# Two weight units as one moving operand of 512 columns in the projection of the other tiles

**Profiler page.** How to read it: one execution, slowest core, us unless ns; L and a number is a source line. 1 busy time by engine, 2 the same in 40 slices (tenths; PEclk the granted TensorE clock), 3 DMA queues, 4 the chain that set the end, 5 groups by cost and what they waited for, 6 DMA issues and landing times.

```text
span 451.3 us, 10257 instructions; the slowest of 8 cores (444.9 to 451.3 us)
## 1 busy us (share of the span) xinstructions
PE 432.4 (96%) x3346; PEld 412.0 (91%) x3351; DVE 282.0 (62%) x497; ACT 237.7 (53%) x468; POOL 204.4 (45%) x227
## 2 busy tenths in 40 slices
PE   5899999999999999899999999999899999999992
PEld 5899999988877699899999999999899999999992
DVE  1666875595433630472779654459679999977822
ACT  3754835654425432573265745547377777665520
POOL 0047437861000110061345593215469899967720
PEclk9699999999999999986999999999899999999997
DMA  7996656340000009994567653449997878783001
GB/s 167 319 241 202 248 204 238 125 182 1 1 1 1 1 4 296 329 318 171 188 197 269 200 188 105 176 163 302 335 359 268 277 272 279 260 280 118 2 1 52
DMA packets 16531, 82.81 MB, mean 183 GB/s; under 512 B 2912, under 2 KB 4592, under 8 KB 8160
## 3 DMA queue, kind: packets, MB, share of 16 engines
q1 hardware_dynamic: 16480, 82.15, 54.8%
HBM read 80.55 MB, written 1.70 MB: 182 GB/s over the span
## 4 chain that ended last, share of the span: by engine, by line
PE 85%; DVE 4%; DMA 4%; issue 3%; ACT 1%; POOL 1%; SPq 0%; DVEq 0%; POOLq 0%; ACTq 0%
PE banks L781 83%; PE banks L785 2%; DMA cv_swa<-in_cv_swa 2%; DMA w_raw<-in_w 2%; DVE w_lo L1334 1%; DVE halves L1368 1%; POOL slot_k L1664 1%; ACT w_hi L1059 0%; DVE h L1372 0%; ACT halves L1059 0%; DVE y L1542 0%; DVE slot_b L1424 0%; DVE act_a L1302 0%; SPq L706 0%; POOLq L674 0%
## 5 line engine op out<-in xcount | busy, mean ns | idle before, releaser
L1340 DVE TENSOR_TENSOR w_lo<-w_raw,w_hi 128x768 fp32r<-128x768 f32 x112 | 131.2, 1191 | 9.8 <-ACT w_hi L1059 7.6
L1628 POOL TENSOR_TENSOR w_lo<-w_raw,w_hi 128x256 fp32r<-128x256 f32 x112 | 118.1, 1071 | 39.0 <-ACT w_hi L1059 39.0
L1059 ACT ACTIVATE w_hi<-w_raw 128x1024 fp32r<-128x1024 f32 x112 | 114.8, 1048 | 6.4 <-DMA w_raw<-in_w 2.9
L781 PE MATMUL banks<-act_a,w_hi 128*128 128x288 f32 x400 | 104.8, 352 | 6.2 <-DVE w_lo L1334 5.0
L781 PE MATMUL banks<-act_a,w_lo 128*128 128x144 f32 x400 | 93.7, 234 | 0.0
L781 PEld LDWEIGHTS banks<-act_a,w_hi 128*128 128x128 f32 x400 | 78.3, 196 | 8.7 <-issue 8.4
L781 PEld LDWEIGHTS banks<-act_a,w_lo 128*128 128x128 f32 x400 | 79.5, 199 | 0.1
L781 PE MATMUL banks<-w_hi,x_hi 128*128 128x256 f32 x232 | 67.8, 292 | 0.0
L781 PE MATMUL banks<-w_lo,x_hi 128*128 128x256 f32 x232 | 65.6, 283 | 0.0
L781 PE MATMUL banks<-w_hi,x_lo 128*128 128x256 f32 x232 | 65.5, 282 | 0.0
L781 PE MATMUL banks<-hidden,w_hi 128*128 128x288 f32 x256 | 62.4, 339 | 0.0
(11 more groups left out here) (223 smaller groups left out, 738.4 us busy)
## 6 DMA issues: line engine op xcount, KB each, us to landing
w_raw<-in_w SPq DMA_DIRECT2D x59, 1024.0 KB, 5.5
x_rows<-in_x_rows SPq DMA_DIRECT2D x8, 512.0 KB, 7.3
x_raw<-in_x_slots SPq DMA_DIRECT2D x7, 512.0 KB, 9.6
w_raw<-in_w SPq DMA_DIRECT2D x4, 256.0 KB, 8.5
w_raw<-in_w SPq DMA_DIRECT2D x2, 512.0 KB, 10.8
ck_diff<-in_ck_diff SPq DMA_DIRECT2D x1, 1024.0 KB, 6.7
xm_raw<-in_mem SPq DMA_DIRECT2D x1, 1024.0 KB, 10.5
cv_diff<-in_cv_diff SPq DMA_DIRECT2D x1, 1024.0 KB, 11.6
```

The source lines that it names most:

```text
L781: return nc.tensor.matmul(out, lhs, rhs, start=start, stop=stop, skip_group_check=True)
L1059: return nc.scalar.activation(out, src, ACT.Copy, **kw)
L1340: last = V.tensor_tensor(lo[:, ks], raw[:, ks], hi[:, ks], ALU.subtract)
L1628: G.tensor_tensor(w_lo(u)[:, ks], w_raw[RAW[u][0]][:, ks], w_hi(u)[:, ks].bitcast(F32), ALU.subtract).then_inc(s_wlo_pool, 1)
```

**Old kernel.**

- time, median of 3 runs: 455.2 us (454.12 to 456.89)
- span of the profiled execution, slowest core: 451.3 us
- spans of the 8 cores in it: 444.9 to 451.3 us
- TensorE busy: 432.4 us, 96% of the span
- VectorE, ScalarE, GpSimd busy: 282.0, 237.7, 204.4 us
- DMA: 82.81 MB, mean 183 GB/s
- share of TensorE in the chain that ended last: 85%

**Task.**

```python
qa, ka, va, qb, kb, vb = project(rmsnorm(hp, g_attn[l]), w_in[l], pos_p)   # one projection, rope on q and k
oa = swa_prompt(qa, ka, va, a_sinks[l])                                    # window of three 64-token chunks
ob = rmsnorm(diff_prompt(qb, kb, vb, lam), g_subln[l]) * (1.0 - lam_init)  # all chunks up to the frame's own
hp = hp + jnp.concatenate([oa, ob], axis=-1) @ w_out[l]
mk, mv = mem_kv(mem_prompt, g_mem[l], w_xkv[l])
hp = hp + cross_attn(rmsnorm(hp, g_cross[l]), mk, mv, w_xq[l], w_xo[l])
hp = hp + sq_relu_mlp(rmsnorm(hp, g_mlp[l]), w_up[l], w_down[l])
# the same layer for the sample streams, with their caches
```

**Modification.** From slot 4 on the key units 0 and 1, and for all slots the value units 7 and 8, are multiplied in one step: the moving operand is 2 x 256 columns from two neighbouring buffers, the result fills a whole bank. The four own value tiles come ahead of the value slots. The buffers of units 2 to 8 are chosen anew so that the paired units are neighbours, unit 4 is loaded ahead in place of unit 7, and two score steps have no fill behind them.

```diff
+    def wide_slot(u, n):
+        add("slot", u, n)
+        big("slot", u + 1, n)
+        slot_out(u, n)
+        slot_out(u + 1, n)
...
     for n in range(4, SLOTS + 1):
         if n < SLOTS:
             add("x_sum", n + 1)
-        slot(0, n)
         if n + 2 <= SLOTS:
             add("x_slot", n + 2)
-        slot(1, n)
+        wide_slot(0, n)
...
-    fill = [("own", 14), ("own", 15), *(("slot", U_VB, n) for n in range(1, SLOTS + 1)),
-            ("own", 16), ("own", 17), *(("slot", U_VB + 1, n) for n in range(1, SLOTS + 1))]
+    fill = [("own", 14), ("own", 15), ("own", 16), ("own", 17), *(("slot", U_VB, n) for n in range(1, SLOTS + 1))]
...
-        own(step[1]) if step[0] == "own" else big(*step)
-        if step[0] == "slot" and step[1] == U_VB + 1:
+        own(step[1]) if step[0] == "own" else wide_slot(*step[1:])
+        if step[0] == "slot":
...
-        f()
+        if e not in (5, 8):
+            f()
...
-    f(); f()
+    f()
     turn(diff_step(3, 1))
     while fill:
         f()
...
-FIRST_RAW, FIRST_HI = [0, 1, 2, 3, 0, 1, 2, 6, 0], [0, 1, 2, 3, 0, 2, 1, 0, 1]
+FIRST_RAW, FIRST_HI = [0, 1, 3, 2, 6, 0, 3, 1, 2], [0, 1, 2, 3, 1, 2, 3, 0, 1]
...
         def bank(x):
             n = BANKS[x][0]
+            if second_half(x):
+                return banks_[:, 512 * n + UC:512 * n + 512]
...
-                        load_unit(3)
-                        load_unit(7)
+                        load_unit(2)
+                        load_unit(4)
...
+                def wide_products(out, u, hi, lo):
+
+                    for k in range(KD):
+                        weights(u, k)
+                        weights(u + 1, k)
+                        pair = slice(RAW[u][0], RAW[u][0] + 2)
+                        to = out[:, 0:2 * UC].rearrange("p (u c) -> p u c", u=2)
+                        mm(to, hi[:, k, :], hi_row[:, :, k, :], k == 0, False)
+                        mm(to, hi[:, k, :], lo_row[:, pair, k, :], False, False)
+                        last = mm(to, lo[:, k, :], hi_row[:, :, k, :], False, k == KD - 1)
+                    return last
```

More of the change, by code:

```diff
@@ L281, with wide_with, second_half @@
 PLAN = schedule()
+def wide_with(x):
+    return ("slot", x[1] + 1, x[2]) if x[0] == "slot" and (x[1] == 0 and x[2] >= 4 or x[1] == U_VB) else None
+def second_half(x):
+    return x[0] == "slot" and wide_with(("slot", x[1] - 1, x[2])) == x
 FIRST, LAST = {}, {}
@@ L330, in with_splits @@
     after, before = {}, -1
-    arrived = {2: 28.0, 3: 44.0, 7: 48.0}
+    arrived = {3: 28.0, 2: 44.0, 4: 48.0}
     for u in range(2, U_END):
@@ L385, in banks @@
             at[x] = at[tile]
+            continue
+        if second_half(x):
+            at[x] = at["slot", x[1] - 1, x[2]]
+            held[at[x][0]] = x
             continue
@@ L554, in build @@
         w_raw = [over(f"w_raw{n}", at, [P, KD, UC]) for n, at in enumerate(raw_at)]
-        w_lo_s = [over(f"w_lo{n}", at, [P, KD, UC], F32R) for n, at in enumerate(raw_at)]
-        w_hi_s = [over(f"w_hi{n}", at, [P, KD, UC], F32R) for n, at in enumerate(hi_at)]
+        lo_row = over("lo_row", raw_at[0], [P, 3, KD, UC], F32R)
+        hi_row = over("hi_row", hi_at[0], [P, 2, KD, UC], F32R)
+        w_lo_s = [lo_row[:, n] for n in range(3)] + [over(f"w_lo{n + 3}", at, [P, KD, UC], F32R)
+                                                     for n, at in enumerate(raw_at[3:])]
+        w_hi_s = [hi_row[:, n] for n in range(2)] + [over(f"w_hi{n + 2}", at, [P, KD, UC], F32R)
+                                                     for n, at in enumerate(hi_at[2:])]
         def w_hi(u):
@@ L724, in _ @@
                             if n == SLOTS:
-                                load_unit(2)
+                                load_unit(3)
                             load_slot(n)
@@ L855, in _ @@
                         once(("slot", n), s_xlo, n)
+                        if wide_with(x):
+                            wide_products(out, u, x_hi[:, n - 1], x_lo[:, n - 1]).then_inc(s_product, 2)
+                            continue
                         last = token_products(out, u, x_hi[:, n - 1], x_lo[:, n - 1])
```

**Estimate beforehand.** The prediction took TensorE, running matmul after matmul in the two wide stages, as the limit. Its terms were 455.2 - 6 (width) - 1.5 (SWA cache wait) + 1 (key outputs) + 0.5 (late splits), about 449 us, range 444 to 456.

**Outcome.** New time over old: 1.0243, so slower.

The changed kernel took 466.92 us (median) against 455.89 us: ratio 1.0243, interval 1.0201 to 1.0285. It is 11 us slower, against a forecast of 449 us. One of its four runs, in which the cores of one die had a lower granted clock, took 513.69 us; such runs are left out of the ratios and of the times of the experiments. Each experiment is compared by its ratio to the kernel before on the same chip (453.1 us there).

The account below looks back on a forecast made before the run.

Parts of the forecast that it names:

- TensorE stays the limit, so the gain reaches the end: In the two wide stages TensorE is the limit and stays so afterwards, so the 6 us saved there reach the end.
- Key outputs bunch: 1 us: Key outputs come in pairs but turn through two buffers, so transposes bunch behind the short own steps: 1 us lost.
- late memory splits: 0.5 us: Both high-part buffers stay occupied until the last wide value step, so the first memory units are split later: 0.5 us lost.
- counter-case of 463 us: Late splits and weight loads meet DMA share 1.00; memory keys wait 8 us, clock stays low, width saves nothing; slower: 0.09.
- The width of the operand: In 11 key and value places, 24 matmuls of 512 columns replace 2 x 24 of 256: 0.55 us each, 6 us saved.
- the 1.5 us wait for the SWA cache: Cache loads are issued earlier against the work that needs them, so most of this wait goes: 1.5 us saved.

**Why the prediction was wrong.**

The forecast was 449 us, 6 us faster; the kernel took 466.92 against 455.89, 11 us slower (ratio 1.0243).

**The main cause.** The change replaced the order in which the buffers of the weights come free. The buffers of a pair come free later, and at the same moment, and the neighbours that a pair needs push other units into buffers that come free late. So some unit's load starts late. TensorE then waits either for copies that stand behind that unit's split in ScalarE's program order, or for the late weights themselves.

The larger loss was of the first kind. At the end of the value steps ScalarE stood 5.5 us at the split of the second memory unit while the last turned probabilities lay ready: TensorE waited 8.3 us, and the stretch up to the output projection grew by 8.7 us (47.0 to 55.7). With that one split moved behind the first memory key step alone, the wait was 1.8 us and the ratio to the kernel before fell from 1.0243 to 1.0105. With unit 2 also early, the same move took the ratio from 1.0210 to 1.0096 on one chip.

The other place is the own tiles behind the keys, where the stretch from the start to the SWA value transposes grew by 6.0 us: unit 2, needed first, had been given the raw buffer that comes free only after the last row sum (load issued at 56.69 us, before at 39.43). On the slowest core TensorE waited 1.5 us for a copy behind its split and 2.6 us for its low part, and the clock was 0.55 for the next 3.8 us. With unit 2 early again the stretch was back at 78.8 us, but hardly any time was won (1.0210): unit 6 was late in its stead. The kernel before with only unit 6's buffer changed took 1.0154 of its time; ScalarE stood 3.4 us at that unit's split, and TensorE waited 2.8 us for its low part, so there the late weight itself was what TensorE waited for.

**"TensorE stays the limit, so the gain reaches the end": this step failed.** TensorE's share of the chain that ended last fell from 85% to 72%, and an 8.3 us wait for ScalarE stood in it. The step was read from a profile in which TensorE was 96% busy and, behind the first 13 us, its slowest core waited for no weight by more than 0.6 us. That slack hung on the order of the buffers, as the run with one buffer number changed shows, and the change replaced that order. The forecast named the late splits, but did not lay the new order of frees, loads and splits against the order of ScalarE's work.

**"Key outputs bunch: 1 us; late memory splits: 0.5 us": mis-sized and for another reason.** The late splits came, at 8.7 us. It was not their own lateness but what stood behind them in the queue. For the key outputs, the kernel before with only the keys paired took 1.0151 of its time. It had a 3.9 us wait for the copies of the key transposes, but by its trace these were held by a split waiting for its load, not by their two buffers. A 2.4 us wait for the cross softmax, far behind the keys, is another part of that loss; its cause was not tested.

**The forecast's counter-case of 463 us** saw about 8 us of waiting and a lower clock in the right stretch. It put the wait at the memory keys and on saturated DMA; the wait was earlier, at the product of the turned probabilities with the values, with a DMA share of 0.73, not 1.00. Its time was near for a reason that was only in part right, and it was given a chance of 0.09.

**The width of the operand: right in kind, mis-sized.** The forecast took 0.55 us a place, 6 us in 11 places, inside a bound of 0 to 0.65, as it held the 0.12 us of a 256-column product for a floor that hides cheap columns. A 512-column product took 0.227 us against two of 0.120, 0.31 us a place: at 0.44 ns a column, 256 columns already account for 0.114 of the 0.120. Issued as two products each, with everything else the same, the eleven places cost 3.0 us more in their two stretches (5.0 us in the total time, with intervals that overlap that).

**As forecast:** the 1.5 us wait for the SWA cache did vanish, but behind a wait of 8.3 us at the step before it. It is absent on all cores with the split moved too, where 1.8 us of waiting are left at that step, so what the term is worth by itself is not shown.

**Still open:** with the split moved and unit 2 early the kernel was at ratio 1.0096, 4.3 us behind the kernel before. The late unit 6 accounts for a stretch 3.8 us longer (19.3 to 23.1) and the stretch up to the output projection is 1.7 us longer, against 2.0 us won in the stretch of the value places; an order of buffers or of splits without these losses was not tried, so whether the pairing can be a net gain is not shown.

**What to carry to other kernels.**

When two steps are merged, write down for every buffer when its last reader ends before and after, which load that releases, and where the first consumer of that load stands in its engine's own order. An engine that works in its program order and also empties accumulators should not meet a wait for a DMA ahead of a copy that TensorE needs: place a split by the time its data can land, not by the count of steps. And price a wider operand by the distance of starts of the narrow one: here 0.120 us for 256 columns left only 0.013 us a pair to win.

**What the runs showed that was not expected.**

One number in the table of buffers, in a kernel with no wide step, cost 7 us (ratio 1.0154, 4.4 to 9.6 us by its interval), more than the 3.0 us that 264 fewer matmuls won in their two stretches.

A wait costs more than its length. Behind waits of 2.6 and 2.8 us the granted clock was 0.55 (72.2 to 76.0 us of the changed kernel) and 0.50 (94.2 to 98.0 us of the kernel before with unit 6 late), where the kernel before had 1.00 from 36 to 100 us. With unit 6 late, the waits of the slowest core in that stretch were 2.8 and 0.9 us, and the stretch was 4.6 us longer (median of the cores).

The Trainium skill, "Trainium Architecture — The Big Picture", section "Inside one NeuronCore", says that each engine has its own instruction stream and that engines meet only at semaphores. The trace agrees: for 5.5 us (to 190.62) ScalarE did nothing, although the input of its next but one instruction had been ready since 183.15.
